# Gate sums of an mLSTM with the tokens held stationary and the eight gate columns streamed

**Profile.** How to read it: one execution, slowest core, us unless ns; L and a number is a source line. 1 busy time by engine, 2 the same in 40 slices (tenths; PEclk the granted TensorE clock), 3 DMA queues, 4 the chain that set the end, 5 groups by cost and what they waited for, 6 DMA issues and landing times.

```text
span 2313.9 us, 35288 instructions
## 1 busy us (share of the span) xinstructions
PE 2290.0 (99%) x12502; PEld 1960.3 (85%) x12502; DVE 1758.4 (76%) x2179; ACT 948.1 (41%) x1166; POOL 178.7 (8%) x180
## 2 busy tenths in 40 slices
PE   8999999999999999999999999999999999999998
PEld 5568888888888888888888888888888888888887
DVE  6757889888888888788987767788886666656665
ACT  2011444544334443344355554554443344433444
POOL 0000006100000000000510000350000000000012
PEclk9999999999999999999999999999999999999999
DMA  9999888677777777777876766666775555555554
GB/s 391 421 377 420 321 313 313 220 286 282 284 276 282 287 282 288 272 282 287 319 284 262 269 257 236 236 264 258 286 281 203 189 190 188 192 184 186 193 202 161
DMA packets 86924, 620.36 MB, mean 268 GB/s; under 512 B 10305, under 2 KB 10565, under 8 KB 11849
## 3 DMA queue, kind: packets, MB, share of 16 engines
q1 hardware_dynamic: 85682, 616.75, 70.1%
q10 hardware_dynamic: 1176, 2.74, 0.3%
HBM read 617.34 MB, written 2.11 MB: 268 GB/s over the span
## 4 chain that ended last, share of the span: by engine, by line
PE 92%; DMA 4%; DVE 2%; issue 0%; ACT 0%; SPq 0%; DVEq 0%; ACTq 0%
PE ps L1351 50%; PE ps L1349 13%; PE ps L1354 13%; PE ps L1296 7%; PE ps L1283 4%; DMA adaw<-ada_dram 4%; PE ps L1260 2%; DVE adaw L840 1%; PE ps L1243 1%; DMA raw<-wts_dram 1%; PE ps L1245 0%; PE ps L1484 0%; PE ps L1307 0%; DVE wlow L831 0%; PE ps L1419 0%
## 5 line engine op out<-in xcount | busy, mean ns | idle before, releaser
L588 ACT ACTIVATE whigh<-raw 128x1024 fp32r<-128x1024 f32 (+1 forms) x692 | 721.0, 1043 | 1001.0 <-PE ps L1351 966.6
L831 DVE TENSOR_TENSOR wlow<-raw,whigh 128x1024 fp32r<-128x1024 f32 (+1 forms) x692 | 841.7, 1219 | 273.9 <-ACT whigh L588 261.1
L1351 PE MATMUL ps<-hn,whigh 128*128 128x512 f32 x3232 | 1018.4, 396 | 0.0
L1351 PE MATMUL ps<-mid,whigh 128*128 128x512 f32 x1856 | 585.1, 396 | 1.0 <-issue 0.6
L1351 PEld LDWEIGHTS ps<-hn,whigh 128*128 128x128 f32 x3232 | 493.2, 189 | 0.2
L1349 PE MATMUL ps<-hn,wlow 128*128 128x256 f32 x1616 | 449.7, 278 | 0.0
L1354 PE MATMUL ps<-hn,wlow 128*128 128x256 f32 x1616 | 448.1, 277 | 0.0
L840 DVE CUSTOM_DVE_ANT_0 adaw<-adaw,cact 128x2048 f32<-128x2048 f32 x152 | 353.3, 2326 | 25.4 <-DMA adaw<-ada_dram 25.1
L1349 PEld LDWEIGHTS ps<-hn,wlow 128*128 128x128 f32 x1616 | 303.4, 188 | 73.9
L1354 PEld LDWEIGHTS ps<-hn,wlow 128*128 128x128 f32 x1616 | 303.8, 188 | 69.3
L1351 PEld LDWEIGHTS ps<-mid,whigh 128*128 128x128 f32 x1856 | 283.4, 189 | 2.3 <-issue 1.4
(11 more groups left out here) (220 smaller groups left out, 1434.6 us busy)
## 6 DMA issues: line engine op xcount, KB each, us to landing
raw<-wts_dram SPq DMA_DIRECT2D x386, 1024.0 KB, 4.8
adaw<-ada_dram SPq DMA_DIRECT2D x152, 1024.0 KB, 6.7
adaw_more<-ada_dram SPq DMA_DIRECT2D x24, 1024.0 KB, 13.5
raw<-ada_dram SPq DMA_DIRECT2D x16, 1024.0 KB, 12.6
work<-wts_dram SPq DMA_DIRECT2D x6, 1024.0 KB, 14.7
x<-xT_dram SPq DMA_DIRECT2D x4, 512.0 KB, 5.5
out_dram<-x SPq DMA_DIRECT2D x3, 512.0 KB, 2.8
lru_space<-lru_w_dram ACTq DMA_DIRECT2D x1, 1024.0 KB, 10.4
```

Of the source, the lines that this page charges most:

```text
L588: act.activation(whigh[:, (2 * s + h) % 4, 0:width], raw[:, place, h * HALF:h * HALF + width], ACT.Copy)\
L831: dve.tensor_tensor(wlow[:, half, 0:width], raw[:, place_of(s, skips), h * HALF:h * HALF + width], whigh[:, half, 0:width].bitcast(F32), A ...
L1351: ins = pe.matmul(ps[:, bank(kind, s), :], whigh[:, half, w], src[:, kk, :, :], start=kk == 0, stop=kk == kts - 1, skip_group_check=True)
```

**Timings so far.**

| what | value |
|---|---|
| median of three runs | 2316.11 us |
| the runs | 2315.34 to 2316.22 us |
| span of the profiled execution | 2313.9 us |
| PE busy | 2290.0 us (99%) |
| PE weight loads busy | 1960.3 us (85%) |
| DVE busy | 1758.4 us (76%) |
| ACT busy | 948.1 us (41%) |
| gate sums on PE (L1419), 32 passes | 7.07 us |
| gate rows on PE (L1425), 4 passes | 1.02 us |
| copy of the gate sums on DVE (L1098) | 0.41 us |

**Reference program.**

```python
def rglru_mlstm_mixer(h, w_in, w_out, conv_w, conv_b, gate_w, gate_b, lam, m_gate_b, m_norm_g):
    ...
    proj = (h @ w_in).astype(f32)
    cuts = np.cumsum([LRU_WIDTH, LRU_WIDTH, MLSTM_QK, MLSTM_QK, MLSTM_WIDTH, MLSTM_WIDTH, MLSTM_HEADS])
    xa, ya, q, k, v, o, ig, fg = jnp.split(proj, cuts, axis=-1)
    ...
    hb = mlstm_chunkwise(q.reshape(B, S, MLSTM_HEADS, MLSTM_DK), k.reshape(B, S, MLSTM_HEADS, MLSTM_DK),
                         v.reshape(B, S, MLSTM_HEADS, MLSTM_DV), ig + mgb[0], fg + mgb[1])
```

**Modification.** The two operands of the gate sums change places. A block of 128 tokens by 128 features of `hn_full` is now stationary and the 8 gate columns stream, once for each of the two halves of the tokens: 32 matmuls in place of 16. The sums then have the tokens on the partitions: 128 partitions by 16 columns, 8 for each half. The copy on DVE takes these 128x16 values. `gate_rows` turns them round: for each kind of gate and each half of the tokens, one matmul with 128 tokens by 4 sums stationary and a full 128x128 identity streaming, so 4 matmuls in place of 2. The rows that come out are where they were before, and nothing behind them is touched.

```diff
-        gate_sum = work[0:2 * HM, 31, :]
+        gate_sum = work[:, 31, 0:4 * HM]
...
                 elif name == "gate_sums":
                     dve.wait_ge(S["gates_summed"], 1)
-                    dve.tensor_copy(gate_sum, ps[0:2 * HM, 4, 0:T])\
+                    dve.tensor_copy(gate_sum, ps[:, 4, 0:4 * HM])\
                        .then_inc(S["gate_halves"], 1)
...
                     pe.wait_ge(S["v_stored"], 1)
-                    for k in range(KT):
-                        ins = pe.matmul(ps[0:2 * HM, 4, 0:T], wg[:, k, :], hn_full[:, k, :], start=k == 0, stop=k == KT - 1)
+                    for j in range(2):
+                        for k in range(KT):
+                            ins = pe.matmul(ps[:, 4, 2 * HM * j:2 * HM * j + 2 * HM], hn_full[:, k, j * P:j * P + P], wg[:, k, :],
+                                            start=j == 0 and k == 0, stop=k == KT - 1, skip_group_check=True)
                     ins.then_inc(S["gates_summed"], 1)
                 elif name == "gate_rows":
 
                     pe.wait_ge(S["gate_halves"], 1)
                     for which in range(2):
-                        ins = pe.matmul(ps[0:HM, 4, which * T:which * T + T], ident_f[0:2 * HM, HM * which:HM * which + HM], gate_sum,
-                                        start=True, stop=True)
+                        for j in range(2):
+                            col = which * T + j * P
+                            ins = pe.matmul(ps[0:HM, 4, col:col + P], gate_sum[:, 2 * HM * j + HM * which:2 * HM * j + HM * which + HM], ident_f,
+                                            start=which == 0 and j == 0, stop=True, skip_group_check=True)
                     ins.then_inc(S["gate_rows"], 1)
```

**Effect.** New time over old: 1.0018, so close to no change.

The changed kernel took 2319.74 us (median of 20 executions, 2317.59 to 2321.67) against 2315.64 for the kernel before (20 executions beside it, 2314.83 to 2316.65): 1.0018 times as long, with a 95% interval of 1.0012 to 1.0024. The forecast was 2321.2, the range 2315.6 to 2323.0. The clock did fall, the fall cost about what was forecast, and 0.9 us of it never reached the end.

A forecast was written before the change was run, and what follows sets the result against it. PE was taken to bound the kernel: 0.30 us for sums and rows plus 2.86 for slow passes and 1.91 for recovery gave 5.07 us, so 2316.11 + 5.1 = 2321.2 us, range 2315.6 to 2323.0.

The forecast's parts named there:

- PE bounds here and behind: From the mixer to the program's end PE sets the time; its waits behind the gates are 2.9 us in all.
- Gate sums, +0.26 us at full clock: Gate sums on PE: 64 passes at 0.112 us, with 0.10 us at the end 7.27 us against 7.01.
- Gate rows, +0.04: Gate rows on PE: 8 passes in place of 4, 0.99 us against 0.95.
- copy, worth nothing: DVE's copy of the gate sums: 0.25 us less, worth nothing because DVE then waits for PE's gate rows.
- The clock falls, 0.57: In the new gate sums, PE's clock drops to half rate because little data streams; chance 0.57.
- Price of a fall, 2.86 + 1.91 = 4.77 us: 28 slow gate-sum passes at 0.102 us more each, 2.86, plus recovery in the next slot's dense matmuls, 1.91 us.
- The waits swallow nothing: PE's waits behind the gates absorb none of the loss; the 0.9 us one moves along with PE.
- The base: Median time of the kernel before, 2316.11 us, to which the forecast added 5.1 us.
- A (the clock holds): In the gate sums weight loads count as much as streaming, so the clock stays full: 2316.4 us; chance 0.38.
- B (cost by columns): Gate-sum passes cost by streamed columns, weight loads hidden: 6.5 us won, 2309.6 us; chance 0.03.
- C (passes wait for each other): Gate-sum passes adding to the same PSUM columns each wait for the one before: 2328 us; chance 0.02.

The follow-up runs named there:

- the groups: Kernel before, old operands, each gate matmul writing in turn to one of four groups of 32 output partitions, partial sums added by the gate rows: 2310.68 us, 0.9979.
- the kernels at full clock: Changed kernel with two gate matmuls behind each dense matmul of slot 0: 2314.80 us; changed kernel streaming its 8 gate columns eight times over: 2314.77 us.
- the 64 columns: Changed kernel with each pass streaming its 8 gate columns eight times over, the extra columns unused: 2314.77 us, 0.9997.
- the halves: Changed kernel with 32 gate-sum passes moved in front of dense slot 0 and 32 left behind it: 2316.18 us, 1.0008.

**Why the prediction was right, and where it was off.**

- **PE bounds here and behind.** Right: 4.98 us lost at the gates come out as 4.1, and 5.16 us won by the groups as 4.9.
- **Gate sums, +0.26 us at full clock.** A little too much: 7.09 us against 7.01 is +0.08, and the slot behind gives 0.04 of it back (7.06 against 7.10). The passes came 0.112 us apart as taken; the 0.10 us at the end did not appear.
- **Gate rows, +0.04; copy, worth nothing.** Right: 0.97 us, and a copy of 0.17 us behind a DVE wait of 2.22.
- **The clock falls, 0.57.** Right, in both profiled executions of the change; all twenty executions, from 2317.59 us up, lie above the 2314.8 of the kernels at full clock. The reason given, that streaming holds the clock and weight loads don't, is shown by the 64 columns: same loads, more streaming, no fall. Two of its grounds are weaker than they read: PE had nothing left to do when the clock fell at the end of the program, so that row says nothing of weight loads, and no run varied the number of rows that data streams through.
- **Price of a fall, 2.86 + 1.91 = 4.77 us.** The sum was right (4.98 and 4.92), its two terms were not: they were 28 slow passes and a recovery as at the start. In the first profile 20 passes were slow and the dense slot lost 2.9 us; in the second it was 34 and 1.4. The recovery was set as a constant that begins when dense work does; the traces show a stretch at 0.50 of the same length in both, so an earlier fall gives a shorter recovery. That the two errors cancelled is partly luck: nothing in the rows of before gave the 10.24 us, and in the halves the clock was low for none to 13.7 us.
- **The waits swallow nothing.** This step failed, by 0.94 us. The prediction held that the wait at L1243 "moves along with PE", because the load behind it is issued behind the same slots. The issue does move along. But in the kernel before the load was late with an instruction transfer inside it, whose place goes by the length of PE's stream, and the change lengthens that.
- **The base.** The forecast stands on a median of three, 2316.11 us, and the median of twenty is 2315.64. Of the 1.46 us between the forecast, 2321.2, and the 2319.74 measured, 0.94 are the wait and 0.47 the base.

By terms: +4.98 for the clock, +0.05 for the sums with the slot behind them (14.15 us against 14.10), +0.01 for the rows, -0.94 for the wait, 4.1 in all, as the medians have it. The profiled span shows 0.3 more, most of it in waits for the weight split (0.8 us at L1351 against 0.4 in the earlier trace rows).

Of the rivals, A (the clock holds) fell for this order of passes; where the clock did hold, the kernels came to 2314.8 and not 2316.4, since the wait goes in that case too. B (cost by columns) fell: 8 and 64 columns cost the same 0.11 us. C (passes wait for each other) fell: they start 0.11 us apart.

The executions of the change spread over 4.1 us where those of the kernel before spread over 1.8. At half of the low time that would be some 5.6 to 13.7 us at 0.50 (2317.59 and 2321.67 less the 2314.8 us of the kernels at full clock, doubled); this is argued only, since both profiled executions had 10.24.

**What to carry to other kernels.**

Before exchanging operands, look at what sets the pace of a pass: one with 8 streaming columns still costs the full weight load (0.112 us), so streaming the thin operand won nothing here, and passes that stream little, in a row, can also cost half of every microsecond that the clock then spends at 0.50, much of it in the dense work behind them. Where thin passes can't be avoided, put them between dense ones; where a matmul uses few columns of the array, run it side by side with others in column groups. And a short wait for a DMA that comes and goes with unrelated edits may hang on where an instruction transfer falls.

**What the runs showed of the hardware that was not expected.**

- The granted clock fell when the thin passes were already over: in the halves' execution of 2316.06 us the last thin pass gave way to dense ones at 157.14 us, and the clock fell at 158.20, for 3.41 us.
- The same program keeps the clock in one execution and loses it twice in another (2313.99 and 2321.24 us).
- Four column groups took 32 passes of 256 columns in 1.85 us, 0.058 us a pass, where one group needs 0.216.
- A transfer of 0.02 MB on the instruction queue goes with 1.5 us more for a 1 MB load (9.3 against 7.8 us), and with 0.94 us of PE's time; 18 small matmuls far ahead in PE's stream moved it away.
